# The second mixer's long filter, worked out in the program's first stage and kept in DRAM

## The chip, the cores and the metric

The program runs on 1 core of a Trainium2 chip. The metric is the device time of one execution in microseconds, a median of several runs. Engines: PE (TensorE), DVE (VectorE), ACT (ScalarE), POOL (GpSimd) and SP (SyncE, which here only issues transfers).

## The reference

Two transformers of two layers each run one after the other on 256 tokens of width 1024 (the first with 256 context tokens besides). What matters here is the second layer of the first one, whose mixer joins grouped attention with a long gated convolution (`hyena`). Its filter depends on weights alone, not on the tokens:

```python
def hyena_filter(length, w1, b1, w2, b2, w3, b3, w4, freq):
    ...
    hdn = jnp.sin(fr * (z @ w1.astype(F32) + b1.astype(F32)))
    hdn = jnp.sin(fr * (hdn @ w2.astype(F32) + b2.astype(F32)))
    hdn = jnp.sin(fr * (hdn @ w3.astype(F32) + b3.astype(F32)))
    hdn = hdn @ w4.astype(F32)
    ...
    h_fwd = hdn[:, :HY_WIDTH] * decay
    h_bwd = hdn[:, HY_WIDTH:] * decay
    k_two = jnp.concatenate([h_fwd, jnp.zeros((1, HY_WIDTH), F32), h_bwd[:0:-1]], axis=0)
    return k_two / jnp.sum(jnp.abs(k_two), axis=0, keepdims=True)

def hyena(u, conv_w, conv_b, w1, b1, w2, b2, w3, b3, w4, freq, skip):
    ...
    kf = jnp.fft.rfft(hyena_filter(length, w1, b1, w2, b2, w3, b3, w4, freq), n=2 * length, axis=0)
    zf = jnp.fft.rfft(z, n=2 * length, axis=1)
    y = jnp.fft.irfft(zf * kf, n=2 * length, axis=1)[:, :length]
    return (x0.astype(F32) * (y + skip.astype(F32) * z)).astype(u.dtype)
```

## The kernel before, in words

The program is a row of stages, each an `nc.Block`: inside it every engine has its own instruction list, and at its end all engines, SP too, meet at a barrier. Weights stream through a ring of three slots in SBUF, in the order of the table `STREAM`; SP issues the transfer of a chunk when the slot three chunks earlier has been read. All transfers that SP issues go into one hardware queue (q1), those of POOL into the software queue (q0).

The first stage (`first_stage`, L2252) loads the parameters (`par`), the tokens (`x`), the constants (`con`), eight chunks of 1 MB of the modulation's weights (`ada`), a small table (`early`) and the first three chunks of the ring. ACT squares the eight feature tiles of x, and PE adds the squares over the partitions (L2319). Then come a square root (ACT, L2303) and a reciprocal (DVE, L2342), by which DVE scales the tiles (L2344). Beside it PE multiplies four blocks of the modulation (`ada_rows`, L2218: 8 products of a 32-column operand with 512 columns each), ACT copies a block's rows (`ada_copy`, L2228), PE folds them to columns (`ada_fold`, L2238), and DVE adds the bias (`ada_add`, L2246). The fold of block b waits for the addition of block b-1. With the fourth addition the modulation is complete: ACT and DVE scale and shift the tiles (L2310, L2351), ACT evaluates an exponential behind a table load (L2312), and DVE ends the stage. POOL meanwhile writes two tables to DRAM; the second, `dist_rows` (2 MB from 8 partitions, L2287), starts near the stage's end, and its landing is what POOL waits for before it loads the neighbour bias into the tile `bias`. As `ada_rows` frees a slot pair, SP refills it (`refill_ada`) for the even mixer's projection, the next stage, which works on the further blocks of the modulation between its tiles.

The odd mixer (`odd_mixer`, L2519) projects, runs grouped attention (`attention_stage`), then works out the filter (`hyena_filter`, L2574) and convolves (`hyena_convolve`, L2656). The filter stage is a chain: three layers of a small product (PE, L2594), six steps of range reduction (DVE, L2631 to L2637) and a sine (ACT, L2619); four products for the terms (L2599); their decay and the even and odd sums (DVE, L2640 to L2644); four absolute values (ACT, L2623); their sum over the partitions (PE, L2604); the reciprocal of that norm (DVE, L2646) beside the spectra of the even and odd parts (PE, L2612, 8 products of 512 columns); and the spectra times the reciprocal (DVE, L2649). `w4` with `decay` and the transform matrix `dft` are the two `hyena` chunks of the ring. Products in f32 stand in the trace as two records each.

## Time and profile before

| | |
|---|---|
| median of 3 runs | 2295.88 us (2295.32 to 2295.99) |
| profiled execution, its own time | 2296.27 us |
| its span, first to last instruction | 2294.5 us |
| mean granted TensorE clock | 0.937 of 2.4 GHz |
| PE busy | 2068.1 us (90%) |
| DVE busy | 1252.7 us (55%) |
| ACT busy | 920.2 us (40%) |
| bytes moved by DMA | 396.27 MB |

The span is 1.8 us below the profiled execution's own time, and that one is 0.4 us above the median. Busy shares are means over stages with different limits: read a stage's own rows for what it is worth.

### The profile page before, as it was taken

Reading aid. Unit: us, or ns where it says so; the run is one execution under the profiler, and the core shown is the slowest. Engines: PE = TensorE matmul, PEld = TensorE weight load, DVE = VectorE, ACT = ScalarE, POOL = GpSimd, SP = SyncE. Lnnn points to the kernel's source line nnn. Section 1 sums busy time; section 2 is a strip of 40 time slices with the busy share of each in tenths; the row PEclk is TensorE's granted clock in tenths of the full one; section 3 lists DMA queues with packets and bytes.
Section 4 is the critical chain, followed back from the end, with each engine's and each line's share of the span. In section 5 each row is a group of like instructions: output and inputs, shape, how many; then the busy total and the mean of one; then the engine's idle time right before and its main releaser. Section 6 shows DMA issues by size and latency. Waiting matters only on the chain. (4 is left out here: it accounts for less than half of the span.)

```text
span 2294.5 us, 30057 instructions
## 1 busy us (share of the span) xinstructions
PE 2068.1 (90%) x11530; PEld 1659.3 (72%) x11530; DVE 1252.7 (55%) x1909; ACT 920.2 (40%) x1463; POOL 31.8 (1%) x50
## 2 busy tenths in 40 slices
PE   5899798899999999956999997889999969999996
PEld 2344357778888866726899874679998958888885
DVE  2235355465344433435776422556656649898885
ACT  2111047343222321302554212644443437777774
POOL 0300000000000000000000000000000000000000
PEclk8899899999999999978999998889999969999998
DMA  9882130223223264202456232025553449999994
GB/s 388 207 271 91 54 129 1 74 93 122 89 92 106 87 256 184 92 19 92 147 183 215 97 115 92 20 92 184 196 185 133 166 176 382 386 384 381 360 377 192
DMA packets 62295, 396.27 MB, mean 173 GB/s; under 512 B 7088, under 2 KB 15408, under 8 KB 20464
## 3 DMA queue, kind: packets, MB, share of 16 engines
q1 hardware_dynamic: 56336, 382.52, 45.2%
q0 software_dynamic: 3776, 10.24, 1.8%
q10 hardware_dynamic: 2080, 2.10, 0.3%
q8 instruction: 69, 1.13, 0.2%
q14 instruction: 34, 0.28, 0.0%
HBM read 377.66 MB, written 17.17 MB: 172 GB/s over the span
## 5 line engine op out<-in xcount | busy, mean ns | idle before, releaser
L2395 PE MATMUL bank<-h_act,ring 128*128 128x256 f32 (+1 forms) x784 | 251.2, 480 | 13.1 <-PEq L2262 5.8
L2395 PEld LDWEIGHTS bank<-h_act,ring 128*128 128x128 f32 x784 | 154.8, 200 | 109.3 <-issue 93.8
L879 PE MATMUL bank<-h_high_ffn,w_high_ffn 128*128 128x256 f32 x704 | 201.7, 286 | 8.2 <-DVE h_low_ffn L439 4.1
L880 PE MATMUL bank<-h_low_ffn,w_high_ffn 128*128 128x256 f32 x704 | 201.4, 286 | 0.0
L881 PE MATMUL bank<-h_high_ffn,w_low_ffn 128*128 128x256 f32 x704 | 201.3, 286 | 0.0
L1981 DVE TENSOR_TENSOR own_w_low<-ring,own_w_high 128x1024 fp32r<-128x1024 f32 (+1 forms) x144 | 182.7, 1310 | 31.6 <-ACT own_w_high L1929 31.1
L872 DVE TENSOR_TENSOR w_low_ffn<-ring,w_high_ffn 128x1024 fp32r<-128x1024 f32 (+1 forms) x120 | 159.1, 1328 | 74.2 <-ACT w_high_ffn L869 74.2
L869 ACT ACTIVATE w_high_ffn<-ring 128x1024 fp32r<-128x1024 f32 (+1 forms) x120 | 137.1, 1145 | 139.7 <-PE bank L881 139.7
L573 DVE RECIPROCAL scr<-scr 128x512 f32<-128x512 f32 (+2 forms) x31 | 81.7, 2635 | 170.3 <-ACT scr L551 170.3
L1929 ACT ACTIVATE own_w_high<-ring 128x1024 fp32r<-128x1024 f32 (+1 forms) x144 | 155.5, 1131 | 46.9 <-PE bank L1845 41.7
L1843 PE MATMUL bank<-own_w_high,own_x_high 128*128 128x512 f32 (+1 forms) x384 | 146.5, 382 | 0.6 <-DVE own_x_low L1952 0.6
L1845 PE MATMUL bank<-own_w_low,own_x_high 128*128 128x512 f32 (+1 forms) x384 | 143.9, 375 | 0.0
L1844 PE MATMUL bank<-own_w_high,own_x_low 128*128 128x512 f32 (+1 forms) x384 | 143.6, 374 | 0.0
L879 PEld LDWEIGHTS bank<-h_high_ffn,w_high_ffn 128*128 128x128 f32 x704 | 137.3, 195 | 8.6 <-DVE w_low_ffn L872 8.6
L879 PE MATMUL bank<-h_high_wide,w_high_wide 128*128 128x512 f32 x352 | 137.9, 392 | 5.7 <-DVE h_low_wide L439 5.7
L880 PE MATMUL bank<-h_low_wide,w_high_wide 128*128 128x512 f32 x352 | 137.6, 391 | 0.0
L881 PE MATMUL bank<-h_high_wide,w_low_wide 128*128 128x512 f32 x352 | 137.5, 391 | 0.0
L880 PEld LDWEIGHTS bank<-h_low_ffn,w_high_ffn 128*128 128x128 f32 x704 | 137.2, 195 | 0.0
L881 PEld LDWEIGHTS bank<-h_high_ffn,w_low_ffn 128*128 128x128 f32 x704 | 137.2, 195 | 0.0
L869 ACT ACTIVATE w_high_wide<-ring 128x1024 fp32r<-128x1024 f32 (+1 forms) x60 | 68.6, 1144 | 128.7 <-PE bank L881 125.8
L879 PE MATMUL bank<-y_high_ffn,w_high_ffn 128*128 128x256 f32 x352 | 99.8, 283 | 0.0
L881 PE MATMUL bank<-y_high_ffn,w_low_ffn 128*128 128x256 f32 x352 | 99.8, 283 | 0.0
(360 smaller groups left out, 4463.7 us busy)
## 6 DMA issues: line engine op xcount, KB each, us to landing
ring<-in_up SPq DMA_DIRECT2D x100, 1024.0 KB, 4.9
ring<-in_down SPq DMA_DIRECT2D x32, 1408.0 KB, 7.8
work<-in_ada SPq DMA_DIRECT2D x26, 1024.0 KB, 14.9
ada_more<-in_ada SPq DMA_DIRECT2D x22, 1024.0 KB, 13.1
bias<-in_up SPq DMA_DIRECT2D x16, 1024.0 KB, 5.7
own_more<-in_up SPq DMA_DIRECT2D x16, 1024.0 KB, 7.9
ring<-in_in_e SPq DMA_DIRECT2D x12, 1024.0 KB, 11.1
ring<-in_in_c SPq DMA_DIRECT2D x12, 1024.0 KB, 4.8
```

The costliest lines, as they stand in the source:

```text
L573: m.vstep.step(dve, dve.reciprocal(rstd[0:r, b, 0:w], root[0:r, b, 0:w]))
L869: return act.activation(self.w_high[:, u % UNITS, 0:self.width], self.raw(u), ACT.Copy)
L872: return dve.tensor_tensor(self.w_low[:, u % UNITS, 0:self.width], self.raw(u), self.w_high[:, u % UNITS, 0:self.width].bitcast(F32), ALU. ...
L879: pe.matmul(out, self.w_high[:, b, w], high, start=start, stop=False)
L880: pe.matmul(out, self.w_high[:, b, w], low, start=False, stop=False)
L881: return pe.matmul(out, self.w_low[:, b, w], high, start=False, stop=stop)
L1843: pe.matmul(out, high, w_high, start=start, stop=False)
L1844: pe.matmul(out, low, w_high, start=False, stop=False)
L1845: return pe.matmul(out, high, w_low, start=False, stop=stop)
L1929: act.activation(s.w_high[:, c % BUFFERS, a * w:(a + 1) * w], s.slot(c)[:, a * w:(a + 1) * w], ACT.Copy)\
L1981: dve.tensor_tensor(s.w_low[:, c % BUFFERS, a * w:(a + 1) * w], s.slot(c)[:, a * w:(a + 1) * w], s.w_high[:, c % BUFFERS, a * w:(a + 1) * ...
L2395: last = pe.matmul(bank[:, 0:tokens], w[:, j * P:(j + 1) * P], m.h[:, j, 0:tokens], start=(j == 0), stop=(j == KT - 1))
```

## The change

The filter is worked out in the first stage, between the steps of the norm and of the modulation, and the filter's four tiles (1 MB) are stored in DRAM (`filter_rows`) at that stage's end. The odd mixer's attention stage, whose SP had nothing to do, loads them back into `work`. The stage `hyena_filter` is gone. The products' operands `w4`, `decay` and half of `dft` come as a new input `filter` (1.5 MB), loaded into the tile `bias` behind par, con and x (con now goes ahead of x); the ring has one `hyena` chunk less. The modulation's rows take banks 0 and 1 in turn, since banks 2, 3 and 7 serve the filter.

```diff
-    ("in_o", 10, 2048), ("hyena", 2, 2048), ("out_o", 4, 2048), ("up1", FT, 2048), ("down1", KT, SLOT),
+    ("in_o", 10, 2048), ("hyena", 1, 2048), ("out_o", 4, 2048), ("up1", FT, 2048), ("down1", KT, SLOT),
...
+        pair = lambda ap: ap.rearrange("p (t c) -> p t c", t=2)
+        self.given = m.bias[:, 0:3 * D]
+        self.w4, self.decay, self.dft = m.bias[0:64, 0:D], pair(m.bias[:, D:2 * D]), m.bias[:, 2 * D:3 * D]
+        self.arg, self.turns, self.red, self.act_out = (m.vals[0:64, 1664 + i * TOK:1664 + (i + 1) * TOK] for i in range(4))
+        self.fwd, self.bwd, self.even, self.odd = (pair(m.scr[:, 2048 + i * D:2048 + (i + 1) * D]) for i in range(4))
+        self.size = [m.bias[:, 3072:3584], m.bias[:, 3584:4096], m.vals[:, 3200:3712], m.vals[:, 1664:2176]]
+        self.rnorm = m.vals[:, 2688:3200]
+        self.filt = m.bias[:, 0:2 * D].rearrange("p (i c) -> p i c", i=4)
+        self.layers = [(m.p("hw1", rows=33), m.c("zT", rows=33)), (m.p("hw2", rows=64), self.act_out),
+                       (m.p("hw3", rows=64), self.act_out)]
...
             sp.dma_start(m.par[:, :], m.dram["par"]).then_inc(m.par_landed.sem, 16)
+            sp.dma_start(m.con[:, :], m.dram["con"]).then_inc(m.con_landed.sem, 16)
             sp.dma_start(m.x[:, :, :].rearrange("p k t -> p (k t)"), m.dram["x"]).then_inc(m.x_landed.sem, 16)
-            sp.dma_start(m.con[:, :], m.dram["con"]).then_inc(m.con_landed.sem, 16)
+            sp.dma_start(f.given, m.dram["filter"]).then_inc(m.filter_input.sem, 16)
...
+            sp.wait_ge(*m.hyena_dve.at(7))
+            sp.dma_start(m.filter_rows.ap(), f.filt.rearrange("p i c -> p (i c)")).then_inc(m.filter_stored.sem, 16)
+            sp.wait_ge(*m.filter_stored.at(16))
...
+            for i in range(3):
+                act.wait_ge(*m.hyena_dve.at(i + 1))
+                act.activation(f.act_out, f.red, ACT.Sin).then_inc(m.hyena_act.sem, 1)
...
+            for t in range(2):
+                act.wait_ge(*m.hyena_dve.at(4 + t))
+                act.activation(f.size[2 * t], f.fwd[:, t, :], ACT.Abs)
+                last = act.activation(f.size[2 * t + 1], f.bwd[:, t, :], ACT.Abs)
+            last.then_inc(m.hyena_act.sem, 1)
...
+            def terms(t):
+                for half, bank in ((0, m.bank[2]), (1, m.bank[3])):
+                    last = pe.matmul(bank[:, :], f.act_out[:, t * P:(t + 1) * P], f.w4[:, half * 512:(half + 1) * 512],
+                                     start=True, stop=True)
+                last.then_inc(m.hyena_pe.sem, 1)
+            def spectrum(part, of):
+                for i, bank in ((0, m.bank[2]), (1, m.bank[3])):
+                    for t in range(2):
+                        at = part * 512 + t * TOK + i * P
+                        last = pe.matmul(bank[:, :], f.dft[:, at:at + P], of[:, t, :], start=(t == 0), stop=(t == 1))
+                last.then_inc(m.hyena_pe.sem, 1)
             pe.wait_ge(*m.con_landed.at(16))
-            for k in range(KT):
-                pe.wait_ge(*m.norm_square.at(k + 1))
-                pe.matmul(norm_bank[:, :], m.c("ones"), sq[:, k % 2, :],
-                          start=(k == 0), stop=(k == KT - 1)).then_inc(m.norm_sum.sem, 1)
+            pe.wait_ge(*m.par_landed.at(16))
+            for i, (w, x) in enumerate(f.layers):
+                if i:
+                    pe.wait_ge(*m.hyena_act.at(i))
+                pe.matmul(m.bank[3][0:64, 0:TOK], w, x, start=True, stop=True).then_inc(m.hyena_pe.sem, 1)
+            def squares(some):
+                for k in some:
+                    pe.wait_ge(*m.norm_square.at(k + 1))
+                    pe.matmul(norm_bank[:, :], m.c("ones"), sq[:, k % 2, :],
+                              start=(k == 0), stop=(k == KT - 1)).then_inc(m.norm_sum.sem, 1)
             pe.wait_ge(*m.setup_dve.at(1))
             pe.matmul(m.bank[6][:, 0:2], m.c("ones", rows=64), lam, start=True, stop=True)
+            squares(range(2))
+            pe.wait_ge(*m.hyena_act.at(3))
+            pe.wait_ge(*m.filter_input.at(16))
+            terms(0)
+            squares(range(2, 5))
+            pe.wait_ge(*m.hyena_dve.at(4))
+            terms(1)
+            squares(range(5, KT))
             pe.wait_ge(*m.silu_c.at(1))
-            for b in range(ADA_FIRST):
-                ada_rows(m, pe, b, m.bank[b])
-                if b >= 1:
-                    ada_fold(m, pe, b - 1, fold_bank)
-            ada_fold(m, pe, ADA_FIRST - 1, fold_bank)
+            ada_rows(m, pe, 0, m.bank[0])
+            pe.wait_ge(*m.hyena_act.at(4))
+            for i in range(4):
+                last = pe.matmul(m.bank[7][:, :], m.c("ones"), f.size[i], start=(i == 0), stop=(i == 3))
+            last.then_inc(m.hyena_pe.sem, 1)
+            ada_rows(m, pe, 1, m.bank[1])
+            ada_fold(m, pe, 0, fold_bank)
+            pe.wait_ge(*m.hyena_dve.at(5))
+            spectrum(0, f.even)
+            ada_rows(m, pe, 2, m.bank[0])
+            ada_fold(m, pe, 1, fold_bank)
+            pe.wait_ge(*m.hyena_dve.at(6))
+            spectrum(1, f.odd)
+            ada_rows(m, pe, 3, m.bank[1])
+            ada_fold(m, pe, 2, fold_bank)
+            ada_fold(m, pe, 3, fold_bank)
...
+            step = lambda ins: m.vstep.step(dve, ins)
+            for i in range(3):
+                dve.wait_ge(*m.hyena_pe.at(i + 1))
+                step(dve.tensor_scalar(f.arg, m.bank[3][0:64, 0:TOK], m.p("hb", i, 1, rows=64),
...
+            def terms(t):
+                dve.wait_ge(*m.hyena_pe.at(4 + t))
+                step(dve.tensor_tensor(f.fwd[:, t, :], m.bank[2][:, :], f.decay[:, t, :], ALU.mult))
+                return dve.scalar_tensor_tensor(out=f.bwd[:, t, :], in0=m.bank[3][:, :], scalar=m.c("row0", t, 1),
+                                                in1=f.decay[:, t, :], op0=ALU.mult, op1=ALU.mult)
+            terms(0).then_inc(m.hyena_dve.sem, 1)
+            step(terms(1))
+            dve.tensor_tensor(f.even, f.fwd, f.bwd, ALU.add)
+            dve.tensor_tensor(f.odd, f.fwd, f.bwd, ALU.subtract).then_inc(m.hyena_dve.sem, 1)
             dve.wait_ge(*m.norm_root.at(1))
-            m.vstep.step(dve, dve.reciprocal(rstd, root))
+            step(dve.reciprocal(rstd, root))
+            ada_add(m, dve, 0, fold_bank)
+            dve.wait_ge(*m.hyena_pe.at(6))
+            step(dve.reciprocal(f.rnorm, m.bank[7][:, :]))
+            def spectrum(part):
+                dve.wait_ge(*m.hyena_pe.at(7 + part))
+                for i, bank in ((0, m.bank[2]), (1, m.bank[3])):
+                    last = dve.tensor_tensor(f.filt[:, 2 * part + i, :], bank[:, :], f.rnorm, ALU.mult)
+                last.then_inc(m.hyena_dve.sem, 1)
+            spectrum(0)
+            ada_add(m, dve, 1, fold_bank)
             for k in range(KT):
                 dve.tensor_tensor(m.h[:, k, :], m.x[:, k, :], rstd, ALU.mult).then_inc(m.norm_scaled.sem, 1)
-            for b in range(ADA_FIRST):
-                ada_add(m, dve, b, fold_bank)
+            spectrum(1)
+            ada_add(m, dve, 2, fold_bank)
+            ada_add(m, dve, 3, fold_bank)
...
-    attention_stage(m, steps, blocks)
-    hyena_filter(m, filt, rnorm)
+    attention_stage(m, steps, blocks, aside=lambda m, sp: load_filter(m, sp, filt))
     hyena_convolve(m, hy, filt, zt, spec)
...
+def load_filter(m, sp, filt):
+    sp.wait_ge(*m.filter_stored.at(16))
+    sp.dma_start(filt.rearrange("p i c -> p (i c)"), m.filter_rows.ap()).then_inc(m.filter_landed.sem, 16)
...
-    dft = m.slot(1)
+    dft = m.slot(0)
...
-            m.refill(sp, [(m.hyena_pe, 0), (m.hyena_pe, 3)])
+            m.refill(sp, [(m.hyena_pe, 3)])
...
+            m.wait_chunk(pe, 0)
...
+            dve.wait_ge(*m.filter_landed.at(16))
...
+        "filter": np.concatenate([np.concatenate([v["hy_w4"][0], np.zeros((64, D), np.float32)]), decay, dft[:, 0:D]], 1),
```

The steps inside are those of the old stage. How PE's list changes in the first stage: before it stood so (L2319 the squares' sums, L2218 `ada_rows`, L2238 `ada_fold`).

```order
L2319 MATMUL bank<-scr,con 128x512 x8
L2322 MATMUL bank<-small,con 128x2
L2218 MATMUL bank<-work,silu_c_rows 32x512 x16
L2238 MATMUL bank<-con,ada_rows 128x2 x4
L2218 MATMUL bank<-work,silu_c_rows 32x512 x8
L2238 MATMUL bank<-con,ada_rows 128x2 x4
L2218 MATMUL bank<-ada_more,silu_c_rows 32x512 x8
L2238 MATMUL bank<-con,ada_rows 128x2 x8
L2330 MATMUL bank<-vals,par 8x512
L2262 UNCONDITIONAL_BRANCH
L495 UNCONDITIONAL_BRANCH
L2395 MATMUL bank<-h_act,ring 128x512 x8
```

Now it begins so. L2370 is a layer of the filter, L2374 the squares' sums, L2353 the terms, L2391 the sum of absolute values (its operands lie in `bias` and `vals`), L2222 `ada_rows`, L2242 `ada_fold`.

```order
L2370 MATMUL bank<-con,par 64x256
L2370 MATMUL bank<-vals,par 64x256 x2
L2378 MATMUL bank<-small,con 128x2
L2374 MATMUL bank<-scr,con 128x512 x2
L2353 MATMUL bank<-bias,vals 128x512 x2
L2374 MATMUL bank<-scr,con 128x512 x3
L2353 MATMUL bank<-bias,vals 128x512 x2
L2374 MATMUL bank<-scr,con 128x512 x3
L2222 MATMUL bank<-work,silu_c_rows 32x512 x8
L2391 MATMUL bank<-bias,con 128x512 x2
L2391 MATMUL bank<-vals,con 128x512 x2
L2222 MATMUL bank<-work,silu_c_rows 32x512 x8
```

And it goes on so, with the spectra at L2362.

```order
L2242 MATMUL bank<-con,ada_rows 128x2 x4
L2362 MATMUL bank<-scr,bias 128x512 x4
L2222 MATMUL bank<-work,silu_c_rows 32x512 x8
L2242 MATMUL bank<-con,ada_rows 128x2 x4
L2362 MATMUL bank<-scr,bias 128x512 x4
L2222 MATMUL bank<-ada_more,silu_c_rows 32x512 x8
L2242 MATMUL bank<-con,ada_rows 128x2 x8
L2405 MATMUL bank<-vals,par 8x512
L2283 UNCONDITIONAL_BRANCH
L499 UNCONDITIONAL_BRANCH
```

Three layers, each behind a wait for ACT's sine, stand ahead of the first sum of squares; terms, norm and spectra stand between the sums and the blocks of the modulation. On ACT the three sines likewise stand ahead of the eight squares.

SP's list at the end of the first stage, before (with the signals waited for):

```order
L275 DMA ring<-in_in_e 128x2048 x3
L2201 DMA work<-in_ada 128x2048 [waits row_ready]
L2201 DMA work<-in_ada 128x2048
L2201 DMA ada_more<-in_ada 128x2048 [waits row_ready]
L2201 DMA ada_more<-in_ada 128x2048
L2262 UNCONDITIONAL_BRANCH
L473 UNCONDITIONAL_BRANCH [waits barrier_Pool_Activation_PE_DVE_SP_release]
```

And now:

```order
L279 DMA ring<-in_in_e 128x2048 x3
L2205 DMA work<-in_ada 128x2048 [waits row_ready]
L2205 DMA work<-in_ada 128x2048
L2205 DMA ada_more<-in_ada 128x2048 [waits row_ready]
L2205 DMA ada_more<-in_ada 128x2048
L2299 DMA filter_rows<-bias 128x2048 [waits hyena_dve]
L2283 UNCONDITIONAL_BRANCH [waits filter_stored]
L477 UNCONDITIONAL_BRANCH [waits barrier_Pool_Activation_PE_DVE_SP_release]
```

The store of the filter waits for DVE's last product, and the branch that ends SP's part of the stage now waits until the store has landed (`filter_stored`).

PE's list from the odd mixer's attention to the convolution, before:

```order
L675 UNCONDITIONAL_BRANCH
L2589 UNCONDITIONAL_BRANCH [waits barrier_Pool_Activation_PE_DVE_SP_release]
L2594 MATMUL bank<-con,par 64x256
L2594 MATMUL bank<-vals,par 64x256 [waits hyena_act] x2
L2599 MATMUL bank<-ring,vals 128x512 [waits chunk_landed2,hyena_act]
L2599 MATMUL bank<-ring,vals 128x512 x3
L2604 MATMUL bank<-scr,con 128x512 [waits hyena_act]
L2604 MATMUL bank<-scr,con 128x512 x3
L2612 MATMUL bank<-scr,ring 128x512 [waits hyena_dve,chunk_landed0]
L2612 MATMUL bank<-scr,ring 128x512 x7
L2587 UNCONDITIONAL_BRANCH
L2670 UNCONDITIONAL_BRANCH [waits barrier_Pool_Activation_PE_DVE_SP_release]
```

And now, where L707 is attention's last product, L2710 and L2718 the first two steps of the convolution:

```order
L707 MATMUL bank<-work,scr 128x64 x7
L679 UNCONDITIONAL_BRANCH
L2705 UNCONDITIONAL_BRANCH [waits barrier_Pool_Activation_PE_DVE_SP_release]
L2710 MATMUL bank<-con,work 128x128 [waits hyena_dve]
L2710 MATMUL bank<-con,work 128x128 x7
L2718 MATMUL bank<-work,ring 128x512 [waits chunk_landed2,hyena_dve]
L2718 MATMUL bank<-work,ring 128x512 x7
```

The eight rows of the filter's products and two branches are gone; the first transform of the convolution waits for the ring's chunk, which the filter stage had waited for before.

## Rows read from the trace of the kernel before

**Rows 1.** The page: busy time, share of the span, instructions.
```profile
PE 2068.1 (90%) x11530; PEld 1659.3 (72%) x11530; DVE 1252.7 (55%) x1909; ACT 920.2 (40%) x1463; POOL 31.8 (1%) x50
```

**Rows 2.** Windows: busy time per engine (and count), granted clock, DMA share, GB/s.
```profile
980.00:1022.70 42.70, 22.72 (x38) 8.49 (x38) 17.85 (x29) 4.72 (x8) 0.00 (x0) 0.65 0.00 0
```

**Rows 3.** Timeline around the filter: start us, us, engine, line, tiles, idle before.
```profile
979.09 0.69 DVE L821 TENSOR_TENSOR h_act<-bank,scr 128x512 f32<-128x512 f32 x1
...
980.17 1.08 PE L2594 MATMUL bank<-con,par 33*64 33x256 f32 x2 [1.35 <-PEq L675]
...
983.72 0.42 ACT L2619 ACTIVATE vals<-vals 64x256 f32<-64x256 f32 x1 [2.31 <-DVE vals L2637]
...
992.29 7.19 PE L2599 MATMUL bank<-ring,vals 64*128 64x512 f32 x8 [2.94 <-ACT vals L2619]
...
1002.29 1.23 DVE L2643 TENSOR_TENSOR scr<-scr 128x1024 f32<-128x1024 f32 x1
...
1004.68 2.19 ACT L2623 ACTIVATE scr<-scr 128x512 f32<-128x512 f32 x4 [12.44 <-DVE scr L2644]
...
1006.92 5.36 PE L2604 MATMUL bank<-scr,con 128*128 128x512 f32 x8 [7.44 <-ACT scr L2623]
...
1012.11 7.03 PE L2612 MATMUL bank<-scr,ring 128*128 128x512 f32 x16
...
1012.32 3.36 DVE L2646 RECIPROCAL work<-bank 128x512 f32<-128x512 f32 x1 [7.67 <-PE bank L2604]
...
1019.26 2.87 DVE L2649 TENSOR_TENSOR work<-bank,work 128x512 f32<-128x512 f32 x4 [3.58 <-PE bank L2612]
...
1022.74 1.22 DVE L2695 TENSOR_TENSOR work<-work 128x1024 f32<-128x1024 f32 x1 [0.62 <-PEq L2587]
...
1024.02 3.63 PE L2675 MATMUL bank<-con,work 128*128 128x128 f32 x16 [4.88 <-DVE work L2695]
```

**Rows 4.** Timeline of the first stage and the start of the next.
```profile
12.99 9.37 PE L2319 MATMUL bank<-scr,con 128*128 128x512 f32 x16 [12.99 <-DMA con<-in_con]
...
22.44 1.28 ACT L2303 ACT_TABLE_LOAD   x1 [1.26 <-PE bank L2319]
...
22.60 1.92 PE L2218 MATMUL bank<-work,silu_c_rows 128*32 128x512 f32 x16
...
24.53 3.35 DVE L2342 RECIPROCAL scr<-scr 128x512 f32<-128x512 f32 x1 [18.88 <-ACT scr L2303]
...
27.92 4.91 DVE L2344 TENSOR_TENSOR h_act<-x_resid,scr 128x512 f32<-128x512 f32 x8
...
38.71 0.15 PEld L2218 LDWEIGHTS bank<-ada_more,silu_c_rows 128*32 128x32 f32 x4 [1.11 <-DMA ada_more<-in_ada]
...
40.97 1.05 PE L2238 MATMUL bank<-con,ada_rows 128*128 128x2 f32 x8
...
43.43 0.17 DVE L2246 SCALAR_TENSOR_TENSOR mod<-bank,par 128x8 f32<-128x8 f32 x1 [1.21 <-PE bank L2238]
...
50.13 9.30 PE L2395 MATMUL bank<-h_act,ring 128*128 128x512 f32 x16 [5.79 <-PEq L2262]
```

**Rows 5.** Windows of the first stage and the stage behind it.
```profile
40.00:45.00 5.00, 4.00 (x26) 2.03 (x18) 1.70 (x7) 1.96 (x4) 0.00 (x0) 0.84 1.01 421
60.00:65.00 5.00, 5.00 (x22) 1.95 (x14) 0.00 (x0) 0.67 (x2) 0.00 (x0) 1.00 0.77 168
```

**Rows 6.** Timeline of TensorE in the even projection.
```profile
84.15 1.93 PE L2218 MATMUL bank<-work,silu_c_rows 128*32 128x512 f32 x8 [3.59 <-DMA work<-in_ada]
...
90.67 1.93 PE L2218 MATMUL bank<-work,silu_c_rows 128*32 128x512 f32 x8 [4.59 <-DMA work<-in_ada]
```

**Rows 7.** DMA issues: KB each, median us from issue to landing.
```profile
dist_rows<-vals POOLq DMA_DIRECT2D x1, 2048.0 KB, 48.7
```

**Rows 8.** One tile's queue entries, window 35 to 42.
```profile
L2201 SPq DMA_DIRECT2D ada_more<-in_ada x2: 328/380/433, 41.1 to 41.5; - x2
...
DMA to landing us min/median/max: 14.9/18.0/21.0
```

More of the change, by code:

```diff
@@ L2303, in _ @@
             act.activation(root, norm_bank[:, :], ACT.Sqrt, bias=m.c("eps"), scale=1.0 / D).then_inc(m.norm_root.sem, 1)
-            for b in range(ADA_FIRST):
-                ada_copy(m, act, b, m.bank[b])
+            ada_copy(m, act, 0, m.bank[0])
+            for b in range(1, ADA_FIRST):
+                ada_copy(m, act, b, m.bank[b % 2])
             act.wait_ge(*m.mod_ready.at(ADA_FIRST))
@@ L2362, in first_stage @@
     m.h_ready.advance(KT)
+    m.hyena_pe.advance(8)
+    m.hyena_act.advance(4)
+    m.hyena_dve.advance(7)
 def load_neighbour_bias(m, pool):
@@ L2718, in hyena_convolve @@
     m.hyena_dve.advance(3)
-    m.chunk += 2
+    m.chunk += 1
 def nsa_mla_mixer(m, gain):
```

94 lines of the change are left out of this document (15 added, 79 removed).

## Prediction

> **What bounds the kernel now.** I read the page first: PE is busy 90% of the span, DVE 55%, ACT 40% [rows 1]. The reader is to see that this mean says little of the two places that the change touches. The windows come next: in the 42.7 us of the filter stage PE is busy 22.7 us, at a mean granted clock of 0.65, DVE 17.9 us, and no byte moves [rows 2]. No engine bounds this stretch; it is a chain. The timeline shows its links [rows 3]: each starts where the one before ends, and the barrier hands over to the convolution 0.62 us after DVE's last product. The first stage, read from its timeline [rows 4], is bound by the arrival of the modulation's chunks (the last lands at 38.7), then by a chain: last block, two folds, the fourth addition at 43.43, scaling, an exponential, a barrier, and PE starts the projection at 50.13. So DMA moves at its full 421 GB/s here [rows 5] while the engines are half idle. Into these gaps the filter goes.
>
> **What is removed.** The attention stage's last DVE operation ends at 979.09 + 0.69 = 979.8, and the convolution's first now starts at 1022.74. With the same 0.6 us for a barrier it can start at 980.4: 42.3 us fewer [rows 3]. All of it lay on the path, since every engine waited at the barriers on both sides.
>
> **What the first stage gains.** I go through it link by link, in us from the span's start.
> - The transfers: par, con and x hold 1108, 2797 and 4096 columns of 128 f32, together 4.1 MB, and all had landed at 12.99, when PE began [rows 4]. With x last, con lands at 13.0 - 2.1 MB / 0.421 = 8.0. The filter's 1.57 MB push everything behind them by 1.57 / 0.421 = 3.7 us, the last chunk of the modulation from 38.7 to 42.4.
> - Three layers: from the first to the terms 992.29 - 980.17 = 12.1 us [rows 3]. From 8.0 they last until 20.1. ACT's squares stand behind the sines and PE's sums behind the layers, so the norm starts at 20.1 plus a square (about 0.6), 20.7, where it had started at 12.99. This is the first loss.
> - Then PE has two sums and two terms, four products of 512 columns. The four terms of the old stage ran wholly at 1.2 GHz behind the same sparse layers, 7.19 us [rows 3]; with this they end at 27.9. The eight sums of before lost only 9.37 - 7.03 = 2.3 us to the lower clock [rows 3, 4], which would make it 26.6. I take the first, its past being the same. Then eight more (three sums, two terms, three sums) at 7.03 / 8 = 0.88 us: 34.9.
> - DVE gets the second terms at 27.9 + 5 x 0.88 = 32.3. A pair of decays takes (1002.29 - 999.48) / 2 = 1.4, the even and odd sums 1004.68 - 1002.29 = 2.4: 36.1. Two absolute values (2.19 / 2 = 1.1) end at 37.2 [rows 3], and PE, which did the first block (1.92 [rows 4]) meanwhile, sums them for 4 x 0.88 = 3.5 us: 40.7.
> - From here PE is the chain: block 1.9, fold 1.05, spectrum 3.5, block 1.9, fold 1.05, spectrum 3.5, block 1.9 = 14.8 us: 55.5. All chunks are there by then.
> - DVE beside it: the norm's root needs ACT after the absolute values, so its table load and root (24.53 - 22.44 = 2.1) and reciprocal (3.35) end at 42.7 [rows 4]. It adds at 43.7, takes the second reciprocal (3.36) to 47.2 and multiplies until 48.6 (2.87 / 2 = 1.4 a pair). The second addition follows the second fold at 50.1, the scaling of the tiles (4.91) ends at 55.1, the last pair at 56.5. The third fold ends at 56.5 too. Neither waits long for the other.
> - Before, third fold to fourth addition took 43.43 - 40.97 = 2.5 us, and from that addition to the next stage 6.7 us [rows 4]. So 55.5 + 2.5 + 6.7 = 64.7, against 50.13: 14.6 us more.
>
> **The added wait.** SP stores the filter at 56.5 and then stands until it has landed, and the barrier with it; behind SP are the refills of the whole projection, and PE, DVE and ACT wait for it at that barrier. Ahead of the store in q1 lie, behind the last chunk's 42.4, the early table (0.5 MB), three ring chunks (3.1) and four refills (4.2), all asked for in time; with the store's 1.05 MB that makes 8.9 / 0.421 = 21.1 us, 63.5, and with a barrier of 0.6, 64.1. That is 0.6 us ahead of the compute's 64.7, so I cost it at nothing; if the cover goes, each us of lateness is one of the end's. The Trainium skill ("DMA: Bandwidth & Descriptors", the section on the anatomy of one DMA) puts about 2 us of fixed cost on each transfer, most of it the receipt from HBM. No row here prices a store's receipt; by that figure the stage would end at 66.1 and the sum would be 1.4 us more.
>
> **Behind it.** The load of the filter (1 MB) goes into the attention stage, some 35 us in which SP had nothing to do, and is needed some 17 us later still: nothing. The exchange of ring chunks: one less, nothing waits for it. The convolution's first products ran at half clock, 3.63 us for eight of 128 columns [rows 3], and do so again, PE having idled; bounds are a gain of 1.8 and, should the transforms behind them (eight of 512 columns) stay at 1.2 GHz as the four terms did, a loss of 7. I take 0. In the even projection PE waits 3.6 and 4.6 us for two refills [rows 6] while `dist_rows` takes 48.7 us [rows 7] and all queues together move 168 GB/s [rows 5]. One more refill, issued at 41.5, landed only at 62.5 [rows 8], 1.2 us after the next could be asked for (50.13 + 9.30 + 1.92 = 61.35 [rows 4]). Now q1 is empty when the projection starts. Bounds: 0 and all 8.2 us; I take 1.2, as `dist_rows` starts about as long before the stage as it did.
>
> **The sum.** 2296.3 (the profiled execution's own time) - 42.3 + 14.6 - 1.2 = 2267.4; the median was 0.4 us lower: 2267.
>
> **The rivals.**
> - The store falls behind `dist_rows`. That transfer starts at about 47.2 + 14.6 = 61.8, when the store still has 1.7 us to go. The last two refills of before landed at 41.1 + 14.9 = 56.0 and 62.5 [rows 8]: 6.5 us apart where 2.5 is the rate. Against it: `dist_rows` had been under way since 47.2 by then. The same 4 us more give a start at 68.1 and 2271; up to 12 us, 2279. The slower side is the full form: the store's last packets stand behind all of `dist_rows`, 61.8 + 48.7 = 110.5. Then 61.0 - 42.3 = 18.7 slower, 2315. It decides from a landing at 64.1 + 28.9 = 93 on; the refills that landed at 84 and 91 amid that transfer [rows 6] say that q1 isn't held so long. The skill's same page (its rules for kernel authors) has an outermost dimension under 16 confine a transfer to that many engines, here 8; a store spread over all 16 would then be as late as those 8. The DMA share of 0.77 beside 168 GB/s [rows 5] fits it.
> - TensorE stays at 1.2 GHz. The first stage had PE busy 4.0 of 5 us and a clock of 0.84 at its end [rows 5]. From 27.9 on, 20 products of 512 columns at 0.9 us more give 18 us: 2285. Against it: dense products brought 2.4 GHz back in the old stage within the norm's four (5.36 us where 3.5 is full speed [rows 3]).
> - The transforms of the convolution run at 1.2 GHz: 2274.
> - The projection loses most of its 8.2 us of waits: 2260, and with the higher clock earlier in the first stage 2258.
> - The filter's time is somehow not given back (another wait takes its place between attention and convolution): 2296 or so. Nothing in the profile speaks for one: the ring's chunk is asked for earlier than before.
>
> **How the numbers follow.** Forecast 0.60 (its own range 2261 to 2273), late store by up to 12 us 0.14, full form 0.03, low clock 0.06, slow transforms 0.06, fast projection 0.09, not given back 0.02. The likeliest is 2267. From 2257 to 2279 lie the forecast, the late store, the slow transforms and the fast projection, 0.89 in all, less their tails. A measurement of this kernel tells about 0.2%, 4.6 us, from nothing. Faster 0.95, the same 0.02, slower 0.03.
>
> **What would show it.** In the changed profile: first layer at about 8, first sum of squares at 20.7, last block ending at 55.5, the projection starting at 64 to 66; the wait ahead of it put down to DVE's or ACT's last operation, not to the store's landing; the convolution's first DVE operation 0.6 us behind attention's last; the two waits of the projection about as long. I am wrong if the store lands well behind 64, if the clock in the window 28 to 55 is below 0.9, or if the projection's waits go.

## The result, and the profile after

| | before | changed |
|---|---|---|
| median (runs) | 2295.65 us (4) | 2272.16 us (4; 2271.1 to 2275.01) |
| profiled execution: own time, span | 2296.27, 2294.5 us | 2271.67, 2269.9 us |
| ratio, 95% interval | | 0.989 (0.9877 to 0.9902) |

The change makes the kernel 1.1% faster: 23.5 us between the medians where 29 were forecast (2267 from 2296). The time lies in the range and in the forecast's own range, 5 us above the number. Two steps missed, and they carry the difference.

The page of the changed kernel, first part, answers to [rows 1]: PE has 8.4 us less busy time for the same 11530 instructions.

```profile
PE 2059.7 (91%) x11530; PEld 1656.3 (73%) x11530; DVE 1252.6 (55%) x1909; ACT 918.4 (40%) x1462; POOL 31.8 (1%) x50
```

The timeline of the changed kernel's first stage and the start of the projection (start us, us, engine, line, operation, tiles, idle before), which answers to [rows 4]. L2370 is a layer, L2374 the squares' sums, L2353 the terms, L2362 a spectrum, L2508 the projection.

```profile
8.11 1.11 PE L2370 MATMUL bank<-con,par 33*64 33x256 f32 x2 [8.11 <-DMA con<-in_con]
...
20.85 3.78 PE L2374 MATMUL bank<-scr,con 128*128 128x512 f32 x4 [2.94 <-ACT scr L2328]
...
24.55 2.63 PE L2353 MATMUL bank<-bias,vals 64*128 64x512 f32 x4
...
27.12 2.97 PE L2374 MATMUL bank<-scr,con 128*128 128x512 f32 x6
...
49.92 3.68 PE L2362 MATMUL bank<-scr,bias 128*128 128x512 f32 x8
...
53.53 1.93 PE L2222 MATMUL bank<-ada_more,silu_c_rows 128*32 128x512 f32 x16
...
55.52 0.80 SPq L2205 DMA_DIRECT2D ada_more<-in_ada  x2
...
56.37 0.43 SPq L2299 DMA_DIRECT2D filter_rows<-bias  x1
...
57.85 0.17 DVE L2250 SCALAR_TENSOR_TENSOR mod<-bank,par 128x8 f32<-128x8 f32 x1 [1.21 <-PE bank L2242]
...
61.62 1.11 POOL L2312 DMA_DIRECT2D dist_rows<-vals  x1 [51.66 <-DVE vals L2463]
...
63.81 0.15 DVE L2466 TENSOR_SCALAR small<-small 128x1 f32<-128x1 f32 x1
...
67.29 8.59 PE L2508 MATMUL bank<-h_act,ring 128*128 128x512 f32 x16 [8.52 <-PEq L2283]
```

The last block ends at 55.46 (55.5 forecast), the fourth addition is at 57.85 (58.0), and DVE's last operation ends at 63.96. In the kernel before, 0.6 us lie between DVE's last operation and the projection; with them PE would have started at about 64.6. It starts at 67.29. The reader sees in the last row that PE had been idle for 8.52 us, where [rows 4] have 5.79. Who held the barrier is in SP's waits (engine and line waited for: us in total, times, longest), window 40 to 75 of the same kernel:

```profile
SPq L2205 <- PE bank L2222: 27.9, 2, 22.3
SPq L2283 <- DMA filter_rows<-bias: 10.0, 1, 10.0
```

SP stood 10.0 us on the store and was free at 66.8: the 2.7 us. The windows of the same stage (busy time per engine with counts, granted clock, DMA share, GB/s) show why it was late:

```profile
45.00:55.00 10.00, 10.00 (x54) 3.85 (x52) 8.42 (x13) 0.60 (x1) 0.00 (x0) 1.00 0.93 366
55.00:62.00 7.00, 3.42 (x26) 2.03 (x18) 4.87 (x14) 4.54 (x9) 0.38 (x1) 0.86 0.89 298
```

The DMA queues did not move 421 GB/s [rows 5] up to the end: 366, then 298. And the last two refills were asked for only when PE had read the fourth block, at 55.5, just ahead of the store. So three transfers of 1 MB, not one, lay between 55.5 and the barrier.

Around the place where the filter was, the changed kernel's timeline answers to [rows 3]. L2731 is the convolution's first operation, L2710 its transposes, L2718 its first transform, L2723 the second, L873 the next stage's first.

```profile
994.70 0.69 DVE L825 TENSOR_TENSOR h_act<-bank,scr 128x512 f32<-128x512 f32 x1
995.79 1.23 DVE L2731 TENSOR_TENSOR work<-work 128x1024 f32<-128x1024 f32 x1 [0.40 <-PEq L679]
997.07 3.78 PE L2710 MATMUL bank<-con,work 128*128 128x128 f32 x16 [2.64 <-DVE work L2731]
...
1002.23 8.76 PE L2718 MATMUL bank<-work,ring 128*128 128x512 f32 x16 [1.38 <-DVE work L2734]
...
1021.00 9.63 PE L2723 MATMUL bank<-ring,work 128*128 128x256 f32 x32 [10.01 <-DVE work L2746]
...
1034.55 1.06 ACT L873 ACTIVATE w_high_out<-ring 128x1024 fp32r<-128x1024 f32 x1 [42.95 <-PEq L2699]
```

The filter stage is gone and nothing took its place: 0.40 us from attention to convolution. But the convolution itself became longer. The timeline of the kernel before has for the first transform and the next stage:

```profile
1029.03 7.13 PE L2682 MATMUL bank<-work,ring 128*128 128x512 f32 x16 [1.38 <-DVE work L2698]
...
1059.71 1.06 ACT L869 ACTIVATE w_high_out<-ring 128x1024 fp32r<-128x1024 f32 x1 [52.84 <-PEq L2664]
```

Where the span's 24.6 us (2294.5 - 2269.9) come from, by these starts:

| stretch | before | changed | difference |
|---|---|---|---|
| to the projection's start | 50.13 | 67.29 | +17.16 |
| from there to attention's last operation | 929.65 | 928.10 | -1.55 |
| attention's end to the convolution's start | 42.96 | 0.40 | -42.56 |
| convolution | 36.97 | 38.76 | +1.79 |
| the rest | 1234.79 | 1235.35 | +0.56 |

### The profile page after: what moved, and what is told of

It is laid out like the page before. It is cut to its first block and busy times, and to the rows that moved or that the text cites. A ratio compares the mean times of both kernels' runs of the same rounds, so it can differ in the third digit from the quotient of the medians.

```text
span 2269.9 us, 30046 instructions
## 1 busy us (share of the span) xinstructions
PE 2059.7 (91%) x11530; PEld 1656.3 (73%) x11530; DVE 1252.6 (55%) x1909; ACT 918.4 (40%) x1462; POOL 31.8 (1%) x50
## 5 line engine op out<-in xcount | busy, mean ns | idle before, releaser
L2508 PE MATMUL bank<-h_act,ring 128*128 128x256 f32 (+1 forms) x784 | 250.0, 478 | 16.2 <-PEq L2283 8.5
L2508 PEld LDWEIGHTS bank<-h_act,ring 128*128 128x128 f32 x784 | 154.2, 199 | 112.0 <-issue 96.4
L873 ACT ACTIVATE w_high_ffn<-ring 128x1024 fp32r<-128x1024 f32 (+1 forms) x120 | 137.1, 1145 | 139.7 <-PE bank L885 139.7
L873 ACT ACTIVATE w_high_wide<-ring 128x1024 fp32r<-128x1024 f32 (+1 forms) x60 | 68.6, 1145 | 128.4 <-PE bank L885 125.5
```

Source lines behind the costliest of these rows:

```text
L873: return act.activation(self.w_high[:, u % UNITS, 0:self.width], self.raw(u), ACT.Copy)
L2508: last = pe.matmul(bank[:, 0:tokens], w[:, j * P:(j + 1) * P], m.h[:, j, 0:tokens], start=(j == 0), stop=(j == KT - 1))
```

## The experiments

All edits are against the changed kernel, but for one. The kernel before ran on the same chip beside each.

**The change again, twice.** The same kernel shows how far one execution stands from another. No edit.

> The changed kernel once more, beside the others. Both theories: the projection starts near 67.3 us, the store of the filter lands near 66.8, DVE's last operation of the first stage ends near 64.0; the time is 22 to 25 us under the kernel before.

Measured: 2272.13 us (2270.28 to 2275.43), ratio 0.9886 (0.9869 to 0.9902), before 2297.66. PE's timeline in the first stage of this execution:

```profile
20.75 3.78 PE L2374 MATMUL bank<-scr,con 128*128 128x512 f32 x4 [2.94 <-ACT scr L2328]
24.46 3.78 PE L2353 MATMUL bank<-bias,vals 64*128 64x512 f32 x4
28.17 5.47 PE L2374 MATMUL bank<-scr,con 128*128 128x512 f32 x6
33.56 1.98 PE L2353 MATMUL bank<-bias,vals 64*128 64x512 f32 x4
```

Four records of 512 columns took 3.78 us, nearly twice the 1.98 of the last row. I read this as 1.2 GHz against 2.4, by the records' durations alone, for the granted clock of the windows of this stage reads 1.00 at either rate. The window of this execution in which eight records took 7.25 us (same columns as the windows above):

```profile
20.00:28.00 8.00, 7.25 (x8) 2.34 (x8) 0.00 (x0) 2.47 (x5) 0.00 (x0) 1.00 1.02 413
```

Further on the two agree: in the first profile's window 1002.2 to 1005.5 four records of 512 columns keep PE busy for 3.27 us, and the granted clock reads 0.50. In the first profile the faster rate came at about 26, here at about 33, with PE equally busy before it. Everything behind shifts: DVE's last operation starts at 67.35, the projection at 70.94, 3.65 us later than in the first profile. The queue meanwhile went dry (same window as above, this execution):

```profile
45.00:55.00 10.00, 10.00 (x56) 4.61 (x49) 7.10 (x9) 1.20 (x2) 0.00 (x0) 1.00 0.57 228
```

The refills of the last block were asked for at 59.1, the store at 59.9, and it landed 10.5 us later, as long as in the first profile (10.4), though far less was ahead of it.

> The changed kernel a third time, as the measure beside it. The projection starts 2.7 us behind what DVE's last operation alone would allow; the sums and terms ahead of the second terms take between 9.4 us and 13.0 us, by when the clock rises; 2270 to 2275.

Measured: 2273.64 us (2271.21 to 2274.97), ratio 0.9893 (0.9876 to 0.9909). Here the terms ran fast from 24.4 (1.98 us), DVE's last operation started at 63.00, and yet the projection started at 68.15: the store, asked for at 55.6, took 12.1 us. So both the clock's rise and the store's time differ between executions of one kernel.

**SP's wait moved to POOL.** The filter's store still ends the stage's transfers, but the barrier no longer waits for it; POOL waits later, ahead of the neighbour bias that overwrites the tile.

```diff
-            sp.wait_ge(*m.filter_stored.at(16))
...
+    pool.wait_ge(*m.filter_stored.at(16))
```

> SP's wait for the store is taken out of the first stage; POOL waits for it instead, ahead of the neighbour bias, whose tile the store reads. Theory A, the store's landing at 66.8 is what ends the first stage: the projection starts 0.6 us behind DVE's last operation, at 64.6, 2.7 us earlier, and the time falls by about 2.7. Theory B, the queue is only waited for at another place: the projection starts at 64.6, but its two waits for refills grow by as much and the time stays within 0.5 us of the changed kernel's.

Measured: 2269.99 us (2269.18 to 2270.23), ratio 0.9878 (0.9861 to 0.9894). The row of its projection's start:

```profile
63.94 9.49 PE L2508 MATMUL bank<-h_act,ring 128*128 128x512 f32 x16 [5.80 <-PEq L2283]
```

PE's idle time is again the 5.8 us of [rows 4], and the projection starts 3.35 us earlier than in the first profile (0.64 of it from DVE's earlier end, 63.32 against 63.96). From there to attention's end it takes 929.9 us where the three executions of the changed kernel took 928.1, 928.6 and 928.8, so 1.1 to 1.8 us came back in this execution. The two waits for refills did not grow (7.9 us together against 8.4), as they would if the same transfers had only been waited for at another place. The 2.1 us between the medians of this run and of the change on the same chip are within their intervals' width; the trace, not the median, shows the step.

**`dist_rows` held back.** POOL issues it only once the store has landed. This tells apart what delayed the store: the 2 MB transfer from 8 partitions, or the three transfers asked for together.

```diff
             pool.wait_ge(*m.table_ready.at(1))
+            pool.wait_ge(*m.filter_stored.at(16))
             pool.dma_start(m.dist_rows.ap().rearrange("c h j -> h c j"), table.unsqueeze(1).to_broadcast([8, P, 512]))\
```

> The changed kernel, but POOL starts the transfer of dist_rows only when the store of the filter has landed; the store's wait stays in the first stage. Theory A, dist_rows (started at 61.6) slowed the last refill (64.2) and the store (66.8): the refills and the store, asked for at 55.5 to 56.4, land at the full rate, the store by 64.5 to 65.0, and the projection starts at 65 to 65.5. Theory B, the queue had run dry before them and they need this long by themselves: the store lands 10.4 us after its issue, within 0.4 us, and the projection starts at 67.3. In both, dist_rows lands 3 to 5 us later, and PE's waits in the projection (8.4 us) grow by 1 to 5 us.

Measured: 2275.56 us (2274.65 to 2276.47, two runs), ratio 0.9907 (0.9886 to 0.9928), before 2298.12. `dist_rows` started at 71.19, behind the store. The issues of this kernel (KB, median us to landing):

```profile
dist_rows<-vals POOLq DMA_DIRECT2D x1, 2048.0 KB, 47.2
filter_rows<-bias SPq DMA_DIRECT2D x1, 1024.0 KB, 10.5
```

10.5 us again, with nothing of `dist_rows` under way. So in this kernel the rival of the late store had the right symptom and the wrong cause. The projection's two waits stayed at 8.4 us, though both theories had them grow.

**The store ahead of the last two refills.** The wait stays.

```diff
-            for b in range(2, ADA_FIRST):
-                refill_ada(m, sp, b)
+            refill_ada(m, sp, 2)
             sp.wait_ge(*m.hyena_dve.at(7))
             sp.dma_start(m.filter_rows.ap(), f.filt.rearrange("p i c -> p (i c)")).then_inc(m.filter_stored.sem, 16)
+            refill_ada(m, sp, 3)
```

> The changed kernel, but SP issues the store ahead of the last two refills instead of behind them; the wait for it stays in the first stage. Theory A, the store lands 10.5 us after its issue because two refills of 1 MB, asked for 0.9 us earlier of an empty queue, go ahead of it: with none ahead it lands 4.8 to 6 us after its issue, ahead of DVE's last operation, and the projection starts 0.6 us behind that operation (64.6 where the clock rises early, 68.0 where late), 2 to 3 us off the time. Theory B, the store itself is slow, as a write to DRAM: it still lands 8 us or more after its issue and the projection starts at 65 or later even where the clock rises early.

Measured: 2270.19 us (2269.12 to 2272.04), ratio 0.9879 (0.9863 to 0.9896). Its issues and its projection's start:

```profile
filter_rows<-bias SPq DMA_DIRECT2D x1, 1024.0 KB, 4.9
```

```profile
63.63 9.37 PE L2508 MATMUL bank<-h_act,ring 128*128 128x512 f32 x16 [5.80 <-PEq L2283]
```

First of the three the store took 4.9 us and landed at 60.3, before DVE's end; the two refills behind it, issued at 55.8 and 56.2, landed after 7.8 and 9.9 us, so here too the third of three lands some 11 us behind the first issue, whichever it is. This settles the late store: it was its place in SP's queue. PE's start came 3.7 us earlier than in the first profile, 0.9 of it from DVE's earlier end (63.02 against 63.96), and 1.6 us went again by attention's end (929.7 against 928.1).

**Sums between the layers.** Four of the eight squares and their sums are issued between the layers, into the chain's gaps; once with SP's wait kept, once with it moved.

```diff
+            for i, (w, x) in enumerate(f.layers):
+                if i:
+                    pe.wait_ge(*m.hyena_act.at(i))
+                pe.matmul(m.bank[3][0:64, 0:TOK], w, x, start=True, stop=True).then_inc(m.hyena_pe.sem, 1)
+                if i:
+                    squares(range(2 * i - 2, 2 * i))
```

> Four of the eight squares and their sums go between the filter's layers, the store's wait stays in the first stage. Compute alone: four sums at up to 1.2 GHz leave the chain behind the third layer, so DVE's last operation should end at 58.5 to 60.5 where it ended at 64.0. Theory A, the stage ends with the queue's last transfer: store lands at 64 to 66.8 all the same, the start of the projection moves by less than 3 us. Theory B, the store follows the compute: projection starts at 62 to 63.

> Both edits of the two kernels before. Theory A: nothing of the queue is waited for in the stage, the projection starts 0.6 us behind DVE's last operation, at 59 to 61, 6 to 8 us earlier than in the changed kernel, and the time falls by 5 to 8 us, to 2264 to 2267. Theory B: part of that is given back as waits for refills in the projection, since the same bytes must have come by then; the time falls by under 4.

Measured: 2269.34 us (2267.93 to 2270.11), ratio 0.9876 (0.986 to 0.9893) with the wait; 2267.41 us (2263.95 to 2268.91), ratio 0.9866 (0.985 to 0.9883) without. PE in the second:

```profile
13.71 3.78 PE L2375 MATMUL bank<-scr,con 128*128 128x512 f32 x4 [0.24 <-ACT scr L2324]
...
18.19 1.98 PE L2375 MATMUL bank<-scr,con 128*128 128x512 f32 x4
...
59.57 10.12 PE L2516 MATMUL bank<-h_act,ring 128*128 128x512 f32 x16 [5.80 <-PEq L2283]
```

With the wait, DVE ended 3.35 us earlier (60.61) but PE started only 2.1 us earlier (65.16, 9.73 us idle): the store set the end. Without it PE started at 59.57, 7.7 us ahead of the changed kernel. Not all of the step between the two is the wait's: DVE ended at 60.61 with it and at 58.96 without, since the second pair of sums ran slow in the one execution (3.78 us from 18.70) and fast in the other (the row at 18.19). Of the 7.7 us, 3.0 were lost again before attention's end (931.1 us); the first products ran slower in this execution (10.12 us against 8.59). The store took 14.2 us there, and nobody waited for it.

**Transfers alone.** The filter is not computed; its input is loaded and what lies in the tile is stored, as soon as the input has landed and the refills are issued. The wait for the store is at POOL, as in the run with the wait moved.

> The filter is not worked out at all: the first stage has its input's load and its store (of whatever the tile holds) but none of its products, sines and sums, and the store's wait is POOL's, as in the second kernel. Theory A, the filter's transfers alone push the modulation's last chunk by 3.7 us: the projection starts at 53.5 to 54.2, so that of the 14.6 us that the compute side gained 3.7 are the transfers' and 10.9 the engines'. Theory B, the gaps held the work and the transfers are nearly all of the cost: the projection starts at 58 or later. The time is about 10 us under the changed kernel's by A.

Measured: 2255.47 us (2253.86 to 2257.08, two runs), ratio 0.9819 (0.9798 to 0.9841). The projection started at 54.70: 4.6 us for the transfers, which push the modulation's chunks back (3.7 forecast), so that of the first stage's 14.4 us about 10 are the engines' work. The time fell by 16.7 us against the changed kernel's, not by the 10 expected. The start of the projection gives 12.6 of the 17.8 between the spans, and 5.6 lie between that start and attention's end (922.5 us against 928.1), which no run here explains.

**Before, without the filter stage.** The one edit of the kernel before: the stage is cut, POOL fills the tile (1.80 us, beside DVE's first operation), and the convolution waits for its own chunk.

> The kernel before with its filter stage left out and nothing in its place (the convolution multiplies by a constant that POOL writes). Theory A, what leaving the stage out gives is its 42.6 us less what the convolution loses by a lower clock: attention's end to the convolution's first operation 1.1 us, the first transform at 8.8 us instead of 7.1; the time is 40.5 to 41.5 us under before. Theory B, the lower clock comes from the changed first stage or the filter's load: the transform takes 7.1 and the time is 42.5 under before.

Measured: 2255.81 us (2253.42 to 2258.55), ratio 0.9817 (0.9801 to 0.9834). Nothing of the first stage differs from before, and still its convolution starts slowly:

```profile
984.36 3.78 PE L2674 MATMUL bank<-con,work 128*128 128x128 f32 x16 [2.64 <-DVE work L2700]
...
989.52 8.81 PE L2683 MATMUL bank<-work,ring 128*128 128x512 f32 x16 [1.38 <-DVE work L2703]
```

8.81 us for a transform that took 7.13 behind the filter. So this loss belongs to the stage's removal, not to the load from DRAM, to the changed first stage or to the ring. The time fell by 42.3 us where 40.5 to 41.5 were expected with the loss and 42.5 without; its interval is 38 to 46 us, so the trace decides here and not the median.

**Idle products before the convolution.** Two products of 512 columns, whose result nobody reads, fill the time in which PE waits for DVE.

```diff
+            for i in range(2):
+                pe.matmul(m.bank[6][:, :], m.c("ones"), m.con[:, 0:512], start=True, stop=True)
             pe.wait_ge(*m.hyena_dve.at(1))
```

> The changed kernel with two idle products of 128x512 in the convolution's PE list ahead of the wait for DVE; their result is overwritten. PE's idle stretch ahead of the first transposes falls from 2.6 us to under 1.2. Theory A, that stretch is what lowers the clock: transposes at 1.9 us instead of 3.8 and the first transform at 7.1 instead of 8.8, 3.5 us off the stage. Theory B, the sparse end of attention has lowered the clock already: the two products run at 1.8 us each, transposes 3.8, and the transform gains at most 1.7.

Measured: 2269.27 us (2266.95 to 2270.92), ratio 0.9882 (0.9865 to 0.9899). L2708 are the idle products, L2712 the transposes, L2720 and L2725 the transforms:

```profile
995.00 3.46 PE L2708 MATMUL bank<-con 128*128 128x512 f32 x4 [1.35 <-PEq L679]
...
998.29 1.95 PE L2712 MATMUL bank<-con,work 128*128 128x128 f32 x16
...
1001.62 7.13 PE L2720 MATMUL bank<-work,ring 128*128 128x512 f32 x16 [1.38 <-DVE work L2736]
...
1018.76 8.71 PE L2725 MATMUL bank<-ring,work 128*128 128x256 f32 x32 [10.01 <-DVE work L2748]
```

The idle products ran mostly at half clock; the transposes behind them took 1.95 us instead of 3.78, the transforms 7.13 and 8.71 instead of 8.76 and 9.63. From attention's last operation (end) to the next stage it is 36.78 us instead of 39.16, a gain of 2.4 us where theory A had 3.5. The windows of the changed kernel, then of this one (the granted clock is the third number from the end):

```profile
995.00:997.00 2.00, 0.00 (x0) 0.00 (x0) 1.60 (x2) 0.00 (x0) 0.00 (x0) 0.57 0.00 0
997.00:1001.00 4.00, 3.78 (x16) 3.49 (x16) 0.13 (x2) 0.00 (x0) 0.00 (x0) 0.50 0.02 4
```

```profile
995.00:998.30 3.30, 3.30 (x5) 1.49 (x6) 1.23 (x1) 0.00 (x0) 0.00 (x0) 0.54 0.02 5
998.30:1001.00 2.70, 1.93 (x17) 1.74 (x15) 0.73 (x2) 0.00 (x0) 0.00 (x0) 1.00 0.00 0
```

In the changed kernel the clock had read 1.00 from 990 to 995, past the end of attention's last product (994.43). Shortening PE's idle stretch to 1.35 us did not keep it up: the idle products started at the lower clock already (0.54). What they did is bring the higher one back before the transposes. The Trainium skill ("TensorE: Matmul & The Clock Gate", Part 1) calls the throttled clock the default, which work releases; both traces agree here, and the next run shows work that did not release it for long.

**Idle products between the layers.** The same means in the first stage: a product of 512 and one of 256 columns behind each layer.

```diff
                 pe.matmul(m.bank[3][0:64, 0:TOK], w, x, start=True, stop=True).then_inc(m.hyena_pe.sem, 1)
+                pe.matmul(m.bank[6][:, :], m.c("ones"), m.con[:, 0:512], start=True, stop=True)
+                pe.matmul(m.bank[6][:, 0:256], m.c("ones"), m.con[:, 0:256], start=True, stop=True)
```

> The changed kernel with idle products (one of 512 and one of 256 columns, 2.7 us at 1.2 GHz) behind each of the three layers, in the 2.9 us in which PE waits for DVE and ACT. The products behind the layers took 3.8 us of two at 1.2 GHz in one profile of the changed kernel and 12.7 us of seven in the other. Theory A, the sparse layers leave the clock low, and when it rises behind them differs between executions: with PE kept busy the first two sums take 2.0 us instead of 3.8 and the terms behind them 2.0 instead of 2.6 or 3.8; DVE's last operation of the stage ends at 61 to 62, and the time is 2 to 5 us under the changed kernel's, with a smaller spread over executions. Theory B, the clock does not answer to work of this kind: sums still 3.8 us, no gain.

Measured: 2276.36 us (2272.63 to 2280.09), ratio 0.9908 (0.9894 to 0.9922), before 2298.24.

```profile
8.99 2.08 PE L2371 MATMUL bank<-con 128*128 128x512 f32 x2
...
20.70 3.78 PE L2376 MATMUL bank<-scr,con 128*128 128x512 f32 x4
24.41 2.09 PE L2353 MATMUL bank<-bias,vals 64*128 64x512 f32 x4
```

My theory fell by the trace: PE was busy nearly all the time from 8 to 24 (3.92 of 4 us in each of the windows 8 to 12 and 12 to 16) and its products stayed at half rate all along; DVE's last operation ended at 63.27, not at 61 to 62. The median doesn't decide it. In the profiled execution the part behind the convolution took 1241.7 us, 6 more than in the others, and the part from the projection's start to attention's end 924.1, 4 less; I have no explanation for either, and it stays open.

**All that helped, together.** Sums between the layers, the wait at POOL, the two idle products before the convolution.

> Squares between the layers, the store's wait moved to POOL, and two idle products ahead of the convolution. Theory A, the three gains add, since each shortens another stretch of the path (3 to 4 us of store wait, 3 to 5 of sums, 2.4 of the convolution): 2264 to 2265, the projection starting at 59 to 60 and the convolution from attention's last operation to the next stage in 36.8 us instead of 39.2. Theory B, the first two are partly one gain and executions differ by 4 us: 2266 to 2268, no faster than with two.

Measured: **2263.44 us** (2261.48 to 2265.22), ratio **0.9851** (0.9836 to 0.9866), the best of all. Its projection starts at 61.20, its transform takes 7.13 us, and its span is 2259.7, 10.2 below the changed kernel's. The gains added, as theory A had it, though PE's start was expected at 59 to 60. From that start to attention's end it took 927.9 us, no more than the changed kernel (928.1), so here nothing of the 6.1 us of earlier start was lost.

## Why the prediction was right where it was, and where it missed

- **What is removed**: 42.3 forecast, 42.56 measured; the barrier took 0.40 us, not 0.62. Right, and the whole effect rests on it.
- **The first stage's compute**: 14.6 forecast, 14.4 measured (DVE's end at 63.96 against 49.53 before). The links stood where they were put: first layer 8.11 (8.0), first sum 20.85 (20.7), second terms done at 32.0 (32.3), absolute values at 37.1 (37.2), their sum at 40.8 (40.7). The first four products took 6.3 us where I had the old stage's 7.19. In another execution of the same kernel the low clock lasted longer and the stage's compute took 3.5 us more, so the agreement to 0.2 us is partly luck; my range for it (four products that end between 26.6 and 27.9, all at full rate behind them) was too narrow, not its number. The sign that I named, a granted clock below 0.9 in the window 28 to 55, would not have shown the longer one: the clock reads 1.00 there in both.
- **The added wait**: here a step failed, "all asked for in time". It took q1's bytes and divided by 421 GB/s, as if the queue were fed without a break. The last two refills are asked for when PE has read the last block: the prediction's own 55.5. From 55.5 on three transfers of 1 MB had to pass, and they took 4.8, 8.3 and (from 56.4) 10.4 us to land. Cost 2.7 us where I put 0. The rate failed too: at 421 GB/s the three are through in 7.5 us, at 63.0, still inside the cover. They took 11.3, for the queues had run nearly empty, and for two us little moved (last two numbers: DMA share, GB/s):

```profile
55.50:57.50 2.00, 1.65 (x15) 1.59 (x15) 0.94 (x3) 0.60 (x1) 0.00 (x0) 1.00 0.69 135
```

  The prediction also set about 2 us of receipt beside the sum, after the Trainium skill ("DMA: Bandwidth & Descriptors", the section on the anatomy of one DMA), which gives that figure for the software queue's path. With it the landing would have been at 65.5, and the store landed at 66.8. A store first in line took 4.9 us where its bytes at 421 GB/s need 2.5, which is 2.4 over and near the figure; a refill first in line took 4.8 as well, so it is no more than a load pays. With the store first of the three the cost is gone, with `dist_rows` away it isn't.
- **The transforms at the lower clock**: costed at 0 within bounds of -1.8 and +7, measured +1.8, nearly all of it one slow start of the first transform (8.76 against 7.13). I had reasoned that PE idles before the transposes in both kernels, which is so (4.88 and 2.64 us), and that all else would repeat. But what PE did before that gap is another thing now: eight products of 512 columns at full rate before, attention's short ones now. That the loss comes from the stage's absence and can be had back by dense products is shown (two runs); what about attention's products counts is not.
- **The projection**: -1.2 forecast, and the first refill it waits for did come 1.5 us earlier after the stage's start (32.5 us behind it, 34.02 before). The waits, though, stayed: 

```profile
99.79 1.06 PE L2222 MATMUL bank<-work,silu_c_rows 128*32 128x512 f32 x8 [2.79 <-DMA work<-in_ada]
...
106.42 1.93 PE L2222 MATMUL bank<-work,silu_c_rows 128*32 128x512 f32 x8 [5.57 <-DMA work<-in_ada]
```

  8.36 us together against 8.18 in [rows 6]. About half of those 1.5 us has nothing to do with the empty queue that the prediction had in mind: the stage's first products took 8.59 us where they had taken 9.30, so PE freed the slots, and SP asked for the refills, 0.7 us earlier after the start (10.50 against 11.22). By the second refill the gain is 1.4 us; in the third profile it is 0.4, with an earlier start 0.1 (wait moved), 0.3 (store ahead), -0.4 (sums between, wait moved) and 1.0 (all three). So this term was right in the one execution partly by luck, and small and unsteady in general. Why an earlier start was partly paid back in three of these runs and not in the fourth is not shown.
- **The sum**: 2296.3 - 42.6 + 14.4 + 2.7 + 1.8 - 1.5 + 0.6 = 2271.7. The two missed terms are 4.5 of the 5.
- **The rivals**: the late store held, at 2.7 us instead of 4 to 12, for another reason than `dist_rows`; its full form did not show. The slow transforms held in a mild form. The low clock in the first stage lasted until 24 to 33 us, never for all of it. The projection kept its waits.
- **The signs**: PE was to start at 64 to 66, behind DVE's or ACT's last operation and not behind the store. It started at 67.29 behind the store, and a landing "well behind 64" was named as a sign of being wrong. So the number came out right while this step of the path did not.

## What to carry to other kernels

Filling a DMA-bound stage's gaps with a chain from elsewhere is worth what the chain cost there, less what it makes late here; look at when each transfer can be asked for, not only at the sum of bytes. Put the transfer that a barrier waits for ahead of those that nobody waits for, or move the wait to its reader. And before cutting a stage, see which clock its last products left to the next one: if the next starts with a wait, a few idle products can bring the clock back, as they did ahead of the convolution and did not in the first stage.

## What the runs showed of the hardware that was not expected

- TensorE stayed at 1.2 GHz through 12.7 us of products without a gap (20.75 to 33.5) in one execution, and rose at 24.4 to 26 in others of the same kernel, read off the durations (the granted clock reads 1.00 there at either rate). Making the stretch ahead of it denser did not bring it earlier (24.4). Moving whole sums there went with a rise at about 18 in one execution, and at about 22.5 in two others with the same first products (four records of sums still took 3.78 us from 18.5 and from 18.7).
- Where the queue had run nearly dry, three transfers of 1 MB asked for within 1 us landed some 5, 8 to 9 and 11 us after the first issue, with the store last or first, with `dist_rows` starting amid them or not. That is 3.1 MB in 11 us, 286 GB/s, against 421 in the full stream. Where more was still ahead of them, the third landed 12 to 15 us after the first issue (changed kernel, third profile: 13.0; sums between the layers: 12.4; the same, wait moved: 15.1).
- `dist_rows` took 46.4 to 49.7 us in the full kernels, wherever it started; with the filter not computed it took 52.4, and there the store, issued 5 us ahead of it, needed 30.2. The store was then still under way when `dist_rows` and, from 65.8, the projection's own refills started; which of them held it was not tried. The run that held `dist_rows` back cleared it only for a store that was half through when `dist_rows` started.
